# Seven block products in place of eight for the keys and values of past blocks 3 to 7

## The chip, the cores and the metric

The kernel runs on the 8 cores of one Trainium2 chip. No core speaks to another; each computes 256 of the 2048 output tokens. Time is device time in microseconds (us) of the slowest core, from the first to the last instruction with what the launch puts around them. The engines of a core are TensorE (PE, the matrix products), VectorE (DVE), ScalarE (ACT), GpSimd (POOL) and SyncE (SP, which here only starts transfers).

## The reference, cut to what matters

```python
h = rms_norm(x, attn_norm_g)                        # x: 2048 tokens x 1024
proj = h @ w_in                                     # 1024 x (7 x 512): q, k, v, rq, f, i, gate
od  = diff_attention(rms_norm(q), rms_norm(k), v)   # 4 heads of 2 maps, block-causal mask
orr = hgrn2_chunked(silu(rq), f, i)                 # gated recurrence
x   = x + concat(rms_norm(od), rms_norm(orr) * silu(gate)) @ w_out
y   = x + (silu(rms_norm(x) @ w_gate) * (rms_norm(x) @ w_up)) @ w_down
```

The change touches the second line, for the columns k and v.

## The kernel before

Each core gets the tokens as 8 blocks of 256: block 0 is its own, blocks 1 to 7 are what it may look back on (what lies ahead is masked). There are three stages: `project_own_and_keys` (stage 1), `mix_tokens` (attention and recurrence) and `feed_forward`.

A product in float32 is made as three products of rounded parts, high by high, high by low, low by high. So every tensor that PE multiplies is first split: ACT writes the high part (a copy that rounds), DVE the low part (source minus high part). The norm of x is applied behind the product: ACT squares x, POOL adds the squares up ("folds"), PE sums them over partitions (`sum_squares`), ACT and DVE make the reciprocal root.

Stage 1 before is a list of 38 units, each 128 tokens by 512 columns: 8 slabs of 128 by three matmuls of 512 columns, 24 in all. The units are K and V (keys, values) of all 8 blocks, two token tiles each, and Q, RQ and GATE of block 0. A key or query tile is then normed head by head (ACT square, DVE reduce, ACT root, DVE reciprocal and scale), turned by PE into PSUM two units later (`NORM_LAG`), split into `stage_hi` and `stage_lo` (`norm_high`, `norm_low`), and every second tile both are stored to device memory by four DMAs (`store_norms`), from where stage 2 loads them (`load_keys`). Values are scaled (ACT) and stored. Input weights and x come through a ring of buffers `raw` in pieces of 512 KB; each piece is one transfer, split by ACT and DVE. All DMAs but one small one are started by SP, in program order: what stands behind a waiting store waits too.

Stage 2 runs over 8 blocks of 16 slots (`quarter`). Per block PE makes a quarter of the F and I products in each slot (weights G_F and G_I), and beside it scores of the own queries against keys: 2 maps of 4 banks of 512 keys (`score`), one per slot. DVE masks a bank and takes its maximum (`mask_scores`, `maximum`), ACT makes the exponentials of a whole map (`exponentiate`), DVE weighs the two maps (`combine`), PE turns the weights (`mix_turned`) and multiplies the values. The first block of stage 2 begins with the F product of block 0, so stage 2 needs x of block 0 split, and G_F.

The order on each engine is written out in the program, one stream per engine with semaphores between them. No scheduler decides anything.

## Time and profile before

| what | value |
| --- | --- |
| time, median of 3 runs | 760.5 us (760.43 to 762.97) |
| the profiled execution: time | 761.8 us |
| its slowest core: span | 760.1 us (the eight: 751.2 to 760.1) |
| PE busy on that core | 739.3 us, 97% |
| DVE, ACT, POOL busy | 397.2, 350.8, 102.9 us |
| matmuls at stage 1 / whole stage 1 | first at 12.47 us, last at 244.92 us |

All times of single instructions are from the profiled execution's slowest core, counted from the start of its span. The share of busy time is a mean over stages, so what a change in stage 1 is worth has to be read from stage 1 and from its border to stage 2.

### The profile page before, as it was taken

The page shows a single profiled execution, that of the slowest core. Times are in us where ns is not written, and L with a number is a line of the kernel's source. Part 1 is how long each engine was busy: PE and PEld are TensorE (multiplying, and loading weights), DVE is VectorE, ACT ScalarE, POOL GpSimd, SP SyncE. Part 2 cuts the span into 40 slices and gives each one's busy share as a digit, 9 for nine tenths or more (in the row PEclk, how much of TensorE's full clock was granted, in tenths as well). Part 3 has the DMA queues.
Part 4 walks back from the last instruction along what each step waited for, and adds up shares of the span by engine and source line. Part 5 has one row for each costly group of instructions (what it writes and reads, how often), then busy time and mean ns, then how long its engine had stood idle before and what let it go on. Part 6 is the DMA issues. An engine that isn't in the chain of part 4 may idle for free.

```text
span 760.1 us, 11125 instructions; the slowest of 8 cores (751.2 to 760.1 us)
## 1 busy us (share of the span) xinstructions
PE 739.3 (97%) x4388; PEld 637.2 (84%) x4388; DVE 397.2 (52%) x613; ACT 350.8 (46%) x479; POOL 102.9 (14%) x94
## 2 busy tenths in 40 slices
PE   3999999999999999999999999999999999999998
PEld 2887898888888888989898989899788888888886
DVE  4563746374264346282836454453964564566441
ACT  5545645553424346263535353555753552345330
POOL 3200220232210970010211111000100000000000
PEclk9999999999999999999999999999999999889899
DMA  9376567555086837354553546282965756673801
GB/s 257 106 172 164 140 150 209 111 167 139 2 227 180 224 115 222 78 145 119 133 123 114 154 106 182 61 235 77 307 174 152 202 145 175 182 214 113 282 1 55
DMA packets 67731, 116.21 MB, mean 153 GB/s; under 512 B 5056, under 2 KB 32960, under 8 KB 67680
## 3 DMA queue, kind: packets, MB, share of 16 engines
q1 hardware_dynamic: 67632, 115.37, 55.2%
q8 instruction: 35, 0.57, 0.3%
q0 software_dynamic: 48, 0.13, 0.1%
q14 instruction: 16, 0.13, 0.1%
HBM read 99.76 MB, written 15.73 MB: 152 GB/s over the span
## 4 chain that ended last, share of the span: by engine, by line
PE 52%; DVE 1%; ACT 1%; issue 1%; ACTq 0%; DVEq 0%
PE ff_prod L1889 6%; PE ff_prod L1887 6%; PE ff_prod L1888 6%; PE ff_prod L1851 4%; PE ff_prod L1853 3%; PE ff_prod L1852 3%; PE mix_prod L1220 3%; PE mix_out L1288 3%; PE mix_prod L1221 3%; PE mix_prod L1222 2%; PE mix_prod L1227 2%; PE mix_prod L1229 2%; PE mix_prod L1228 2%; PE mix_state L1298 1%; PE mix_turned L1272 1%; PE mix_scores L1244 1%
## 5 line engine op out<-in xcount | busy, mean ns | idle before, releaser
L1652 DVE TENSOR_TENSOR ff_w_lo<-ff_raw,ff_w_hi 128x1024 fp32r<-128x1024 f32 x74 | 87.8, 1230 | 25.6 <-ACT ff_w_hi L1553 25.0
L1553 ACT ACTIVATE ff_w_hi<-ff_raw 128x1024 fp32r<-128x1024 f32 x74 | 73.4, 1053 | 24.0 <-PE ff_prod L1853 23.3
L1887 PE MATMUL ff_prod<-ff_w_hi,ff_h_hi 128*128 128x512 f32 (+1 forms) x192 | 75.0, 391 | 0.0
L1889 PE MATMUL ff_prod<-ff_w_hi,ff_h_lo 128*128 128x512 f32 (+1 forms) x192 | 74.6, 389 | 0.0
L1888 PE MATMUL ff_prod<-ff_w_lo,ff_h_hi 128*128 128x512 f32 (+1 forms) x192 | 74.4, 388 | 0.0
L1099 DVE CUSTOM_DVE_ANT_0 mix_expo<-mix_scores,mix_past_mask 128x512 f32<-128x512 f32 x48 | 33.1, 690 | 71.8 <-PE mix_scores L1245 71.8
L993 ACT ACTIVATE mix_wt<-mix_turned 128x512 f32<-128x512 f32 x32 | 19.2, 599 | 60.5 <-PE mix_turned L1272 60.4
L1889 PEld LDWEIGHTS ff_prod<-ff_w_hi,ff_h_lo 128*128 128x128 f32 x192 | 38.4, 200 | 6.7
L1888 PEld LDWEIGHTS ff_prod<-ff_w_lo,ff_h_hi 128*128 128x128 f32 x192 | 38.5, 201 | 6.6
L1887 PEld LDWEIGHTS ff_prod<-ff_w_hi,ff_h_hi 128*128 128x128 f32 x192 | 38.4, 200 | 6.5
L1099 DVE CUSTOM_DVE_ANT_0 mix_expo<-mix_scores,mix_own_mask 128x512 f32<-128x512 f32 x16 | 11.1, 691 | 51.3 <-PE mix_scores L1245 51.3
L1220 PE MATMUL mix_prod<-in_x_hi_past,in_w_b_hi 128*128 128x256 f32 x128 | 37.9, 296 | 0.0
L1220 PE MATMUL mix_prod<-in_x_hi_own,in_w_b_hi 128*128 128x256 f32 x128 | 37.6, 294 | 0.0
L1221 PE MATMUL mix_prod<-in_x_lo_own,in_w_b_hi 128*128 128x256 f32 x128 | 36.1, 282 | 0.0
L1221 PE MATMUL mix_prod<-in_x_lo_past,in_w_b_hi 128*128 128x256 f32 x128 | 36.1, 282 | 0.0
L1222 PE MATMUL mix_prod<-in_x_hi_past,in_w_b_lo 128*128 128x256 f32 x128 | 36.1, 282 | 0.0
L1222 PE MATMUL mix_prod<-in_x_hi_own,in_w_b_lo 128*128 128x256 f32 x128 | 36.1, 282 | 0.0
L1851 PE MATMUL ff_prod<-ff_w_hi,ff_f_hi 128*128 128x512 f32 x88 | 35.2, 400 | 0.0
L1853 PE MATMUL ff_prod<-ff_w_hi,ff_f_lo 128*128 128x512 f32 x88 | 35.1, 399 | 0.0
L1852 PE MATMUL ff_prod<-ff_w_lo,ff_f_hi 128*128 128x512 f32 x88 | 35.1, 399 | 0.0
L1576 ACT ACTIVATE ff_f_hi<-ff_turned 128x512 fp32r<-128x512 f32 (+1 forms) x12 | 6.2, 561 | 61.2 <-PE ff_turned L1842 61.2
L982 ACT ACTIVATE mix_expo<-mix_expo,all_neg_max 128x2048 f32<-128x2048 f32 x16 | 32.1, 2004 | 4.2 <-DVE all_neg_max L1108 4.1
(289 smaller groups left out, 1961.4 us busy)
## 6 DMA issues: line engine op xcount, KB each, us to landing
mix_keys<-keys SPq DMA_DIRECT2D x64, 256.0 KB, 4.7
...
```

The source lines that it names most:

```text
L1099: nc.vector.tensor_tensor_reduce(out=expo[:, m, n * BANK:(n + 1) * BANK], in0=scores[k % 2][:], in1=mask, scale=1.0, scalar=2 * MASKED, op ...
L1220: pe.matmul(dst, wh[:, c, feat], xh[:, c, :], start=c == 0, stop=False)
L1221: pe.matmul(dst, wh[:, c, feat], xl[:, c, :], start=False, stop=False)
L1222: last = pe.matmul(dst, wl[:, c, feat], xh[:, c, :], start=False, stop=c == KS - 1)
L1553: nc.scalar.activation(w_hi[i % SPLITS][:], raw[i % RING][:], ACT.Copy).then_inc(hi_made, 1)
L1652: nc.vector.tensor_tensor(w_lo[i % SPLITS][:], raw[i % RING][:], w_hi[i % SPLITS][:].bitcast(F32), ALU.subtract).then_inc(lo_made, 1)
L1851: pe.matmul(out[:], hi[:, k, tok], wh[:, cols], start=first, stop=False)
L1852: pe.matmul(out[:], hi[:, k, tok], wl[:, cols], start=False, stop=False)
L1853: last = pe.matmul(out[:], lo[:, k, tok], wh[:, cols], start=False, stop=final)
L1887: pe.matmul(out, h_hi[:, k + m, tok], wh[:, m, :], start=k + m == 0, stop=False)
L1888: pe.matmul(out, h_hi[:, k + m, tok], wl[:, m, :], start=False, stop=False)
L1889: last = pe.matmul(out, h_lo[:, k + m, tok], wh[:, m, :], start=False, stop=k + m == KS - 1)
```

## The change

**The products.** For blocks 3 to 7 the 256 x 1024 by 1024 x 1024 product (keys and values side by side) is seen as two by two blocks: tokens in two tiles, inputs in two halves of 512, columns keys and values. The eight block products become seven (`p1` to `p7`) of sums of the blocks, each 4 slabs by three matmuls, 12 of 512 columns. Some of the seven are added up in PSUM (p2 on p1, p4 on p7, p3 on p5), the others by DVE out of PSUM (`add_product`). The weight sums are made once, from pieces `pair` that hold matching quarters of all four weight blocks (`w_pair`, laid out by the host) and from `t3`; x sums are made per block by POOL (`combine_x`), and each of the seven left operands is split by ACT and DVE (`a_high`, `a_low`, 128 x 512 each). Blocks 0 to 2 stay as they were.

**The order.** All of block 0's products come first (K, Q, V, RQ, GATE), then blocks 1 and 2, then 7 products for each of blocks 3 to 7 in the order p1, p6, p7, p5, p2, p4, p3. Keys of block 3 to 7 come out of p2 and p4, values out of p5 and p3. Step n of the lists `works_at`, `TURNED`, `SUMMED_AFTER` says what each engine does beside job n; a low part `a_low` is made one step behind its high part. Since the buffers of x of block 0 are used for other left operands, x of block 0 is loaded and split a second time (`again`) at the end of stage 1 for stage 2. The weights G_I are loaded behind the first four key loads of stage 2 and split by ACT and DVE inside the first block of stage 2. The last key tile is turned, split and stored there too. In the first block of stage 2 the scores run banks 0 to 2 of both maps, then bank 3 of both. In `feed_forward` four weight transfers are issued earlier and x2's load waits for one more semaphore.

The diff, cut to its core (`@@` and unchanged helpers left out):

```diff
-    def weights(g, quarters=range(4)):
-        return [("w", g, k) for k in quarters]
-
...
+    jobs = [(g, 0, i) for g in (K, Q, V, RQ, GATE) for i in range(2)]
+    OWN = len(jobs)
+    jobs += [(g, b, i) for b in range(1, PLAIN + 1) for g in (V, K) for i in range(TT)]
+    FIRST = len(jobs)
+    SEVEN = range(PLAIN + 1, BLOCKS)
+    jobs += [(p, b, 0) for b in SEVEN for p in PRODUCTS]
...
+    def turned_after(n):
+
+        p, b, _ = jobs[n]
+        return n + (2 if n < OWN or (p == "p2" and b == BLOCKS - 1) else 3)
...
+    works_at[-1] = [("x", 0, 0), ("w", K, 0), ("w", K, 1), ("x", 0, 1), ("w", K, 2), ("w", K, 3)]
+    works_at[0] = [("w", Q, q) for q in range(4)]
+    works_at[1] = [("w", V, 0), ("w", V, 1)]
+    works_at[2] = [("w", V, 2), ("w", V, 3)]
+    works_at[4] = [("w", RQ, 0), ("w", RQ, 1)]
...
+    works_at[10] = [("pair", 0)]
+    works_at[11] = [("x", 2, 0), ("x", 2, 1)]
+    works_at[12] = [("pair", 1)]
+    works_at[13] = [("pair", 2)]
+    works_at[14] = [("sq", 3, 0), ("sq", 3, 1), ("pre", 3)]
+    works_at[15] = [("pair", 3), ("sq", 3, 2), ("a", 3, 0)]
+    works_at[16] = [("sq", 3, 3), ("t3", 0), ("t3", 1), ("a", 3, 1)]
+    works_at[17] = [("t3", 2), ("t3", 3), ("a", 3, 2)]
...
+    for pos, step in zip(range(3, NP), range(FIRST, FIRST + NP)):
+        works_at[step].append(("a", 3, pos))
+    for n in range(job(4, 0), N):
+        step = max(n - 6, (21, 22, 22, 23, 23, 24, 25)[n - job(4, 0)] if n < job(5, 0) else 0)
+        works_at[step].append(("a", jobs[n][1], (n - FIRST) % NP))
+    SUMMED_AFTER = {10: 1, 14: 2, 19: 3, job(3, 6): 4, **{job(b - 1, 5 if b == 5 else 4): b for b in range(5, BLOCKS)}}
+    ROOTS_AT = {0: 0, 10: 1, 14: 2, 20: 3, job(4, 0): 4, **{job(b - 1, 6): b for b in range(5, BLOCKS)}}
+    last = BLOCKS - 1
+    for n, work in enumerate([("w", G_F, 0), ("w", G_F, 1), ("w", G_F, 2), ("w", G_F, 3)]):
+        works_at[job(last, 1 + n)].append(work)
+    works_at[job(last, 6)].append(("again", 0))
+    works_at[N] += [("again", 1)]
+    works_at[N + 1] += [("w", G_I, k) for k in range(4)]
...
+                if step == 0:
+                    for k in range(2):
+                        wait_landed(pool, ("x", b, k))
+                    if b > SEVEN.start:
+                        pool.wait_ge(a_lo, a_index(b - 1, PRODUCTS.index("p5")) + 1)
+                    out = nc.gpsimd.tensor_tensor(s1_work, a21, a22, ALU.add)
+                elif step == 1:
+                    pool.wait_ge(gate_stored, 16 * CH)
+                    out = nc.gpsimd.tensor_tensor(s2_work, s1_work, a11, ALU.subtract)
+                elif step == 2:
+                    pool.wait_ge(sq_made, 4 * b + 2)
+                    out = nc.gpsimd.tensor_tensor(a21, a11, a21, ALU.subtract)
+                else:
+                    pool.wait_ge(a_lo, a_index(b, PRODUCTS.index("p2")) + 1)
+                    pool.wait_ge(sq_made, 4 * b + 4)
+                    out = nc.gpsimd.tensor_tensor(a12, a12, s2_work, ALU.subtract)
...
+            def a_high(work):
+                _, b, pos = work
+                k = a_index(b, pos)
+                if b > SEVEN.start:
+                    act.wait_ge(unit_done, job(b - 1, pos) + 1)
+                else:
+                    act.wait_ge(unit_done, FIRST if pos >= 3 else FIRST - 4)
+                if PRODUCTS[pos] in ("p5", "p7", "p6", "p3"):
+                    act.wait_ge(combined_x, 4 * (b - SEVEN.start) + {"p5": 1, "p6": 2, "p7": 3, "p3": 4}[PRODUCTS[pos]])
+                nc.scalar.activation(a_place(pos)[0], a_source(b, pos), ACT.Copy).then_inc(a_hi, 1)
...
+            def add_product(n, out, kept):
+
+                p, b, _ = jobs[n]
+                nc.vector.tensor_tensor(out, prod[bank_of(n)][:], kept, ALU.add).then_inc(added, 1)
+                dve.wait_ge(added, sum_of(b, p))
+                dve.sem_inc(prod_free[bank_of(n)], 1)
...
+                if n > FIRST and n - 2 in norm_jobs and n - 2 >= FIRST:
+                    norm_scale(n - 2)
+                if n > FIRST and jobs[n - 1][0] == "p2":
+                    norm_reduce(n - 1)
+                if n > FIRST:
+                    for work in works_at[n - 1]:
+                        if work[0] == "a":
+                            a_low(work)
+                for work in works_at[n]:
+                    if work[0] in ("x", "w", "again"):
+                        plain_low(work)
+                    elif work[0] == "pair":
+                        pair_low(work)
+                    elif work[0] == "t3":
+                        third_low(work)
+                    elif work[0] == "a" and n < FIRST:
+                        a_low(work)
+                if n in ROOTS_AT:
+                    x_reciprocals(ROOTS_AT[n])
+                if n < FIRST and n in TURNED:
+                    norm_low(dve, TURNED[n])
+                if n > FIRST and n - 1 in TURNED:
+                    norm_low(dve, TURNED[n - 1])
+                if n > FIRST and jobs[n - 1][0] == "p4":
+                    norm_reduce(n - 1)
+                if 0 <= n < N:
                     finish(n)
-                if n in roots_at:
-                    row_reciprocals(roots_at[n])
+                if n < FIRST and n in norm_jobs:
+                    norm_reduce(n)
+                    norm_scale(n)
+                if n in ROOTS_AT:
+                    row_reciprocals(ROOTS_AT[n])
...
+            def product(n):
+                p, b, _ = jobs[n]
+                pos = PRODUCTS.index(p)
+                wait_bank(n)
+                pe.wait_ge(a_lo, a_index(b, pos) + 1)
+                if b == SEVEN.start:
+                    pe.wait_ge(pair_lo, 2 * HALF if p == "p7" else HALF)
+                out, (ah, al), (bh, bl) = prod[bank_of(n)], a_place(pos), b_place(p)
+                for k in range(HALF):
+                    pe.matmul(out[:], ah[:, k, :], bh[:, k, :], start=k == 0 and p in ("p1", "p6", "p7", "p5"), stop=False, skip_group_check=True)
+                    pe.matmul(out[:], ah[:, k, :], bl[:, k, :], start=False, stop=False, skip_group_check=True)
+                    last = pe.matmul(out[:], al[:, k, :], bh[:, k, :], start=False, stop=k == HALF - 1, skip_group_check=True)
                 last.then_inc(unit_done, 1)
...
 
-            sp.wait_ge(*before.x_past_units)
+            sp.wait_ge(*before.b21_free)
+            sp.wait_ge(*before.queries_stored)
+            load_queries(0)
             for qt in range(TT):
                 sp.dma_start(own_mask[:, qt, TB:BANK], key_mask[:, TB:BANK]).then_inc(mask_in, 16)
             sp.dma_start(past_mask[:], key_mask[:, BANK:SEQ]).then_inc(mask_in, 16)
             sp.wait_ge(*before.most_keys_stored)
-            sp.wait_ge(*before.row_rstd_made)
-            load_queries(0)
-            for store in before.store_last_values[:TT]:
+            sp.wait_ge(*before.t4_free)
+            for k in range(K_RING):
+                load_keys(k)
+            before.load_last_weights()
+            for store in before.store_last_values:
                 store(sp)
             before.store_last_keys(sp)
-            sp.wait_ge(*before.splits)
-            for k in range(K_RING - 1):
+            for k in range(K_RING, KEY_BANKS + 2):
                 load_keys(k)
-            for store in before.store_last_values[TT:]:
-                store(sp)
-            load_keys(K_RING - 1)
```


**SP at the border of the stages.** First before: its stores and loads around the branch into stage 2 (`keys<-proj_stage` are the four stores of a key tile pair, `mix_keys<-keys` the loads of stage 2, `proj_raw<-in_w_in` loads of weights).

```order
L806 UNCONDITIONAL_BRANCH
L855 DMA mix_own_mask<-in_key_mask 128x256 x2
L856 DMA mix_past_mask<-in_key_mask 128x1536
L833 DMA mix_q_hl<-queries 128x512
L835 DMA mix_q_lh<-queries 64x512 x2
L261 DMA values<-all_rv 128x512 x2
L269 DMA keys<-proj_stage_hi 64x4x256 x2
L269 DMA keys<-proj_stage_lo 64x4x256 x2
L830 DMA mix_keys<-keys 128x512 x3
L261 DMA values<-all_gate 128x512 x2
L830 DMA mix_keys<-keys 128x512 x5
```

And of the changed kernel, the same place:

```order
L1205 UNCONDITIONAL_BRANCH
L1233 DMA mix_q_hl<-queries 128x512
L1235 DMA mix_q_lh<-queries 64x512 x2
L1258 DMA mix_own_mask<-in_key_mask 128x256 x2
L1259 DMA mix_past_mask<-in_key_mask 128x1536
L1230 DMA mix_keys<-keys 128x512 x4
L452 DMA proj_raw<-in_w_in 128x1024 x4
L395 DMA values<-all_rv 128x512 x2
L403 DMA keys<-proj_stage_hi 64x4x256 x2
L403 DMA keys<-proj_stage_lo 64x4x256 x2
L1230 DMA mix_keys<-keys 128x512 x4
```

The first four key loads now stand ahead of the last key stores, the four G_I weight loads and the last two value stores between them, and the other four key loads behind the last key stores.

**DVE at the end of stage 1.** Of the kernel before, from the last key tile (`L450` is `norm_low`, `L426` weights' low parts) to the first masks of stage 2 (`L1099`):

```order
L450 SCALAR_TENSOR_TENSOR proj_stage_lo<-proj_turned,proj_qk_gs,proj_stage_hi 128x4x128
L426 SCALAR_TENSOR_TENSOR in_w_a_lo<-proj_raw,in_w_a_hi 128x512 x4
L450 SCALAR_TENSOR_TENSOR proj_stage_lo<-proj_turned,proj_qk_gs,proj_stage_hi 128x4x128
L426 SCALAR_TENSOR_TENSOR in_w_a_lo<-proj_raw,in_w_a_hi 128x512 x4
L1052 UNCONDITIONAL_BRANCH
L1151 MEMSET mix_own_mask 128x64
```

And of the changed kernel, from the sum of the last norms of stage 1 on (names with their numbers) (`L753` adds a product, `L760` reduces and `L769`, `L772` scale a key tile, `L698` splits x of block 0 again, `L421` is `norm_low`, `L694` weights' low parts):

```order
L760 TENSOR_REDUCE proj_head_sum<-proj_norm0 128x8
L753 TENSOR_TENSOR all_gate<-proj_prod1,all_score 128x512
L769 RECIPROCAL proj_head_rrms<-proj_head_rms 128x8
L772 SCALAR_TENSOR_TENSOR proj_norm0<-proj_prod3,all_rstd,proj_head_rrms 128x512
L698 TENSOR_TENSOR in_x_lo_other<-proj_raw1,in_x_hi_other 128x1024
L760 TENSOR_REDUCE proj_head_sum<-all_state 128x8
L753 TENSOR_TENSOR all_rv<-proj_prod2,all_score 128x512
L769 RECIPROCAL proj_head_rrms<-proj_head_rms 128x8
L772 SCALAR_TENSOR_TENSOR all_state<-all_gate,all_rstd,proj_head_rrms 128x512
L698 TENSOR_TENSOR in_x_lo_other<-proj_raw2,in_x_hi_other 128x1024
L421 SCALAR_TENSOR_TENSOR proj_stage_lo<-proj_turned0,proj_qk_gs,proj_stage_hi 128x4x128
L1460 UNCONDITIONAL_BRANCH
```

Ahead of the branch into stage 2, where the weights G_I stood, now stand the last sums (p4, p3), block 7's two key tiles and both second splits of block 0's x, one on each side of the sum of p3.

**DVE in the first block of stage 2**, of the changed kernel (`L1507` masks a bank of scores, with its accumulator read behind it, `L694` makes low parts of G_I, `L1516` takes a map's maximum), from the last quarter of G_I on:

```order
L694 SCALAR_TENSOR_TENSOR in_w_a_lo<-proj_raw,in_w_a_hi 128x512 x2
L1507 ISA mix_expo,all_bank_max<-mix_scores,mix_past_mask 128x512
L1507 ISA all_bank_max 128x1
L1477 TENSOR_TENSOR mix_z<-mix_prod,in_rstd_bc 128x512
L1507 ISA mix_expo,all_bank_max<-mix_scores,mix_past_mask 128x512
L1507 ISA all_bank_max 128x1
L1516 TENSOR_REDUCE all_neg_max<-all_bank_max 128x1
L1507 ISA mix_expo,all_bank_max<-mix_scores,mix_past_mask 128x512
L1507 ISA all_bank_max 128x1
L1516 TENSOR_REDUCE all_neg_max<-all_bank_max 128x1
L1523 RECIPROCAL all_inv<-all_total 128x2
L1525 SCALAR_TENSOR_TENSOR all_ratio<-all_total,all_neg_lam,all_inv 128x1
```

The low parts of G_I stand between the masks of the first six banks (the earlier quarters above these rows in the same way); the two last banks, each with its maximum, come together at the end, and behind these rows follows the weighing of the maps. In the kernel before, a map's maximum stood behind its own four banks.

## Rows read from the trace of the kernel before

**Rows 1.** The page: busy time, and the chain that ended last.

```profile
PE 739.3 (97%) x4388; PEld 637.2 (84%) x4388; DVE 397.2 (52%) x613; ACT 350.8 (46%) x479; POOL 102.9 (14%) x94
PE 52%; DVE 1%; ACT 1%; issue 1%; ACTq 0%; DVEq 0%
```

**Rows 2.** Windows of 20 us: busy time (x instructions), granted clock, DMA share, GB/s.

```profile
220.00:240.00 20.00, 20.00 (x95) 16.50 (x95) 11.20 (x16) 9.38 (x16) 0.00 (x0) 1.00 0.54 164
```

**Rows 3.** Timeline of PE, stage 1's beginning: start, duration, idle before.

```profile
17.30 0.63 PE L596 MATMUL proj_prod<-in_w_a_hi,in_x_lo_own 128*128 128x512 f32 x1
17.73 0.60 PE L594 MATMUL proj_prod<-in_w_a_hi,in_x_hi_own 128*128 128x512 f32 x1
18.62 0.39 PE L594 MATMUL proj_prod<-in_w_a_hi,in_x_hi_own 128*128 128x512 f32 x1
18.85 0.40 PE L595 MATMUL proj_prod<-in_w_a_lo,in_x_hi_own 128*128 128x512 f32 x1
39.89 0.60 PE L548 MATMUL proj_turned<-all_ident,all_state 128*128 128x128 f32 x4
40.24 0.48 PE L573 MATMUL proj_prod<-proj_w_vhi,in_x_hi_own 128*128 128x512 f32 x1
```

**Rows 4.** Timeline of PE at its wait inside stage 1.

```profile
73.90 0.39 PE L575 MATMUL proj_prod<-in_w_b_hi,in_x_lo_own 128*128 128x512 f32 x1
76.41 0.47 PE L573 MATMUL proj_prod<-in_w_a_hi,proj_x_hi 128*128 128x512 f32 x1 [2.12 <-DVE proj_x_lo L420]
76.72 0.40 PE L574 MATMUL proj_prod<-in_w_a_lo,proj_x_hi 128*128 128x512 f32 x1
```

**Rows 5.** Timelines of SP and ACT around an early store of keys.

```profile
47.46 1.32 SPq L269 DMA_DIRECT2D keys<-proj_stage_hi  x2
48.82 2.00 SPq L269 DMA_DIRECT2D keys<-proj_stage_lo  x2
56.09 0.69 ACT L360 ACTIVATE proj_stage_hi<-proj_turned,proj_qk_gs 128x512 fp32r<-128x512 f32 x1 [5.27 <-DMA keys<-proj_stage_lo]
```

**Rows 6.** Groups by shape, 0 to 262 us: busy, mean ns of one, idle before.

```profile
L420 DVE TENSOR_TENSOR in_x_lo_past<-proj_raw,in_x_hi_past 128x1024 fp32r<-128x1024 f32 x6 | 8.6, 1435 | 6.6 <-ACT in_x_hi_past L334 6.3
L443 DVE RECIPROCAL in_rstd_bc<-proj_rms_bc 128x256 f32<-128x256 f32 x8 | 14.0, 1753 | 1.2
L461 DVE TENSOR_REDUCE proj_head_sum<-all_state 128x8 f32<-128x512 f32 x9 | 6.1, 676 | 0.9 <-DVE in_x_lo_past L420 0.2 <-DVE proj_x_lo L420 0.2
L477 DVE TENSOR_TENSOR all_rq<-proj_prod,in_rstd_bc 128x512 f32<-128x512 f32 x2 | 1.4, 678 | 0.0
L334 ACT ACTIVATE in_x_hi_past<-proj_raw 128x1024 fp32r<-128x1024 f32 x6 | 6.0, 1050 | 4.6 <-PE proj_prod L575 4.4 <-ACT all_rv L384 0.2
```

**Rows 7.** Timelines of POOL and DVE: the same operations beside each other and alone.

```profile
25.89 1.27 POOL L314 TENSOR_TENSOR all_attended<-all_attended 128x512 f32<-128x512 f32 x1 [6.53 <-ACT all_attended L326]
185.09 2.22 POOL L314 TENSOR_TENSOR all_attended<-all_attended 128x512 f32<-128x512 f32 x1 [15.26 <-ACT all_attended L326]
185.01 3.38 DVE L420 TENSOR_TENSOR proj_x_lo<-proj_raw,proj_x_hi 128x1024 fp32r<-128x1024 f32 x2
198.51 2.48 DVE L420 TENSOR_TENSOR in_x_lo_past<-proj_raw,in_x_hi_past 128x1024 fp32r<-128x1024 f32 x2 [5.28 <-ACT in_x_hi_past L334]
```

**Rows 8.** Timelines of PE and SP at the border of the stages.

```profile
245.15 0.28 PE L1220 MATMUL mix_prod<-in_x_hi_own,in_w_b_hi 128*128 128x256 f32 x1
241.17 2.75 SPq L269 DMA_DIRECT2D keys<-proj_stage_lo  x2
243.96 2.17 SPq L830 DMA_DIRECT2D mix_keys<-keys  x3
250.44 0.48 PE L1244 MATMUL mix_scores<-mix_keys,mix_q_hl 128*128 128x512 f32 x1 [0.82 <-issue]
```

**Rows 9.** Timelines of DVE and PE at the first block's weights.

```profile
268.51 2.35 DVE L1120 SCALAR_TENSOR_TENSOR mix_expo<-mix_expo,all_ratio 128x2048 f32<-128x2048 f32 x1
270.92 0.62 PE L1272 MATMUL mix_turned<-all_ident,mix_expo 128*128 128x128 f32 x3
```

991 lines of the change are left out of this document (636 added, 355 removed).

## The prediction

> **What bounds the kernel now.** I read the page first: PE is busy 97% of the span, and in the chain that ended last PE has 52% where no other engine has more than 1% [rows 1]. So time is saved only by taking matmuls away or by taking PE's waits away, and lost only where PE comes to wait. Next the windows: inside stage 1 a stretch of 20 us has PE busy for all 20 at the full clock, with DVE at 11 and ACT at 9 [rows 2]. So stage 1 is PE's, and the other engines have about half of it to spare. Then PE's timeline. Matmuls of 512 columns start 0.23 apart in the steady state, but 0.43 apart in the first microseconds of the stage [rows 3]. Turning a key tile takes 0.35 until the next matmul [rows 3]. There is one long idle, 2.12 us for the low part of a past x [rows 4]. At the border stage 2 starts without a wait 0.23 behind the stage's last matmul, and the first score waits 0.82 [rows 8]. The first weights are turned at 270.92, that is 25.8 behind the border, 0.06 behind the end of `combine` on DVE [rows 9].
>
> **What goes.** Five blocks lose 96 - 84 = 12 matmuls each, 60 in all, at 0.23 in a stage that PE bounds: -13.8. The idle of 2.12 goes: it is a wait for the x of a past block, and in the new order x of block 1 is asked for while RQ is still multiplied and used only behind GATE: -2.1. If that x came late all the same, 0.
>
> **What the stage's beginning adds.** All of block 0 comes first, so weights V, Q, RQ and GATE are wanted in one go. ACT splits them in its queue, and in that queue stands `norm_high` of Q, which waits for the stores of block 0's keys. Now such a store holds ACT from its first issue at 47.46 until 56.09, 8.6 us [rows 5]. In the new order the first issue falls at about 45.4, so ACT goes on at 54.0 and RQ's third weight quarter is split at about 58.3; PE is there at 57.1. I take +1.2; from below 0 (the store lands earlier), from above 4 (the 5.27 that ACT waited for it [rows 5] less one split).
>
> **What blocks 3 to 7 add.** PE needs 84 x 0.23 = 19.3 a block, two turns 0.7 and a sum of squares, about 21. DVE: 7 low parts of 128 x 512 at 0.62 (half of the 1.24 that one of 128 x 1024 takes alone [rows 7]) 4.3; 5 sums out of PSUM at 0.68 [rows 6] 3.4; two key tiles, each a reduce of 0.68 [rows 6] and two more like it and a small one, 4.4; the row reciprocal 1.75 [rows 6] and releases: 14 to 15. ACT: 7 high parts, 4 squares, 7 copies or scalings of 128 x 512 at 0.69 [rows 5] 12.4, roots 1.3: 13.7. POOL: 4 sums of x at 1.27 [rows 7], 7 folds at half of that width, 9.5 to 10. None reaches 21, so in the steady blocks these cost nothing: PE's products cover them, and the nearest, a key tile's turn three products behind p4, has by my walk 0.75 us to spare. If that cover goes, each microsecond DVE is late costs one, five times over. Block 3 is not steady: before it DVE makes the weight sums (4 times 6 operations, then 4 of t3) and the first low parts, and the low part of its p4 comes late: +1.3, from 0 to 6 (all of one row reciprocal and six small operations ahead of it).
>
> **The border.** This is where the change pays. Before, x of block 0 was kept. Now it is split again, and DVE's order holds it behind the last sums: the first half's low part stands behind p4's sum (its high part on ACT behind p4's square), the second half's behind the sum of p3, the last product, because ACT scales p3's values first. From p3's last matmul: DVE still finishes half 0 and the reduce of p4 (to +1.6), adds p3 at 0.68, ACT scales at 0.69, splits high at 1.05 [rows 6], DVE low at 1.24: with the semaphores between them +6.0. One of the key tiles' turns lies inside it (0.4), so +5.6. From below 3 (half 0 done in time), from above 8 (1.435 as the mean of a low part [rows 6], a collision more).
>
> In the first block of stage 2 three more things come. (a) The fifth key load stands behind the last key store on SP. That store waits for the last tile's turn in slot 1, its high and its low part, about +6.8 behind the border; the store's four issues take 3.3 to 4.1 [rows 5, 8]; then a load, 6.5 from issue to use (243.96 to 250.44 [rows 8]). That is +17 against a fifth score due at +12.4. With the quicker of the stores and a load that lands sooner, +15. So PE waits 2 to 5 there. (b) The four quarters of G_I are split between the masks, due in slot 8. (c) Both maps' maxima come together behind the eighth bank, so two exponentials and `combine` (2.35 [rows 9]) stand in a row behind it, where before one exponential was hidden behind the second map's scores. By my walk the first weights are turned 30.5 behind the border, against 25.8 now; 0.4 of it is the moved turn's own work: +4.3, from +2.5 (keys land soon) to +7.
>
> **The rest at nothing.** Extra transfers (eight weight pairs and two halves of x, 5 MB) lie under products: DMA is at 0.54 in a steady stretch [rows 2]. If they were not hidden, each 512 KB piece late costs its landing once. The earlier transfers of `feed_forward` have no PE wait to remove: 0 to -0.5.
>
> **Sum.** -13.8 - 2.1 + 1.2 + 1.3 + 5.6 + 4.3 = -3.5. Against the profiled execution, 761.8: 758.3. It lies 1.3 above the median of 760.5, so I predict 757.0.
>
> **Rivals.** *The border is mostly hidden.* If half 0 is split in time and the store of keys issues in 3 and lands in 4, the border costs 3 + 2.5 instead of 9.9, and with RQ and block 3 at 0: -13.8 - 2.1 + 5.5 = -10.4, 750.1; with RQ and block 3 as I take them, 752.6. For it: ACT and DVE are idle half of the stage. Against: each step of the walk is a chain, where idle shares do not help. I count 752 as this case.
>
> *DVE and POOL shut each other out* (slower). Beside DVE's low part POOL's sum took 2.22 instead of 1.27, and DVE's two low parts took 3.38 instead of 2.48 [rows 7]. POOL was at such work for about 5 us a block and idle in the rest (14% busy over the span [rows 1]); it will now run 10 of 21 us beside 4.3 us of DVE operations of just this kind. If each of a block's 7 low parts waits out a whole POOL sum, DVE gets 7 x 1.27 = 8.9 more: 24 against PE's 21, +3 a block, +15 over five: 772 with the other terms. It decides from 6 us a block on; a loss of 2 a block gives 767. Against: the measured loss was 0.9 for two, which is 3 a block, inside the 6 to spare. The Trainium skill (SBUF — State Buffer, "Who interferes with whom") states that a VectorE operation with two SBUF inputs and a GpSimd operation that reads SBUF exclude each other for a whole instruction. By that rule 4.3 and 10 would still fit into 21 one behind the other, but with the wrong order at the tight turn PE would wait; these rows, where both got longer but neither by the other's whole length, agree in part.
>
> *PE restarts slowly.* Behind an idle of 6 us the first dozen matmuls could run 0.43 apart as at the start [rows 3]: 12 x 0.2 = +2.4, 759.4. Against: behind 2.12 idle the next start was 0.31 on, not 0.43 [rows 4]. No row shows 6.
>
> **Numbers.** Forecast 0.55, its own range 754 to 761; border hidden 0.18; DVE and POOL 0.12; slow restart 0.15. About 0.5%, 3.8 us, is what a measurement of this kernel tells from no change. Under 756.7 lie the hidden border and some 0.25 of the forecast: 0.43. Over 764.3 lie the collisions and little else: 0.14. Between: 0.43. For 8 in 10 the range goes from 751.5 (most of the hidden border) to 765 (the forecast with its upper bounds at RQ and block 3).
>
> **What would show it.** Right: stage 1's matmuls 60 fewer at the same pace; no idle at the first past block; an idle of about 6 between the last product and the first F product, released by the second low part of x; an idle of 2 to 5 at the fifth score; first weights turned about 30 behind the border. Wrong: a PE wait in each of blocks 4 to 7 for a low part or a bank (then DVE bounds them); an idle border of under 3; stage 2's first matmuls twice as far apart as its later ones.

## The result, and the profile after

The changed kernel takes 777.4 us (median of 4 runs, 775.6 to 779.4), beside 761.0 us (760.4 to 763.0) for the kernel before on the same chip: a ratio of 1.0177 [1.0117, 1.0237]. It is slower by 16.4 us. In some executions, of both kernels and in the experiments, two or four cores are granted a lower clock than the others and run 10 us or more longer: such cores are left out of the stretches below where it falls into them, ratios marked * take in such executions, and one run has no others. I had predicted 757.0, with 751.5 to 765.0 as the range, so the prediction was wrong, and in its sign. The profiled execution took 776.5; its slowest core spans 774.8.

The page after, the lines that answer to [rows 1] (busy time with its share and instructions; the chain that ended last):

```profile
PE 732.6 (95%) x4328; PEld 629.6 (81%) x4328; DVE 460.2 (59%) x693; ACT 375.8 (48%) x544; POOL 143.0 (18%) x134
PE 47%; DVE 1%; ACT 1%; issue 0%; ACTq 0%; DVEq 0%
```

The 60 matmuls are gone (4388 to 4328), but PE's share fell from 97% to 95%. What PE waited for, on the same core from 20 to 290 us (engine, operation, line, releaser: total, times, longest):

```profile
PE proj_prod L970 <- DVE in_x_hi_other L709: 6.5, 1, 6.5
PE mix_prod L1647 <- DVE in_x_lo_other L698: 5.7, 1, 5.7
PE mix_scores L1671 <- DMA mix_keys<-keys: 3.2, 1, 3.2
PE proj_turned L432 <- DVE proj_norm L772: 2.2, 1, 2.2
PE mix_prod L1647 <- DVE in_x_lo_mine L1466: 1.7, 1, 1.7
PE mix_turned L1699 <- DVE mix_expo L1528: 1.5, 1, 1.5
PE proj_prod L970 <- DVEq L755: 1.2, 1, 1.2
PE proj_sums L884 <- POOL proj_folded_sq L486: 0.7, 1, 0.7
```

These are 22.7 us of waits, where the kernel before, on its slowest core, had two, 2.12 [rows 4] and 0.82 [rows 8]. Each has its place in the order: the first product of block 3 (`p1`), the border (5.7 and 2.2), the fifth score, block 1's x in stage 2, the first weights.

**Block 3.** PE's timeline at `p1` (start, duration, idle before it): 

```profile
128.88 0.77 PE L970 MATMUL proj_prod<-in_w_b_hi,in_x_hi_other 128*128 128x512 f32 x1 [6.47 <-DVE in_x_hi_other L709]
129.44 0.63 PE L971 MATMUL proj_prod<-in_w_b_hi,in_x_hi_other 128*128 128x512 f32 x1
132.85 0.51 PE L970 MATMUL proj_prod<-in_w_b_hi,in_x_hi_other 128*128 128x512 f32 x1
```

Behind the idle, ten matmuls start 0.43 apart (0.56, then 0.43, at last 0.35), and from 133.20 on 0.23 again: 2.0 us more. What DVE did ahead of `p1` (L725 sums the last weight pair, L729 its low parts, L709 the low part that PE waits for), and what POOL did beside it (L505 a sum of block 3's x; L520 one sum of a weight pair, the first row that of the pair before):

```profile
118.53 4.84 DVE L725 SCALAR_TENSOR_TENSOR proj_raw<-proj_raw 128x512 f32<-128x512 f32 x3
123.30 1.75 DVE L729 TENSOR_TENSOR in_w_a_lo<-proj_raw,in_w_a_lo 128x512 fp32r<-128x512 f32 x1
124.97 1.21 DVE L729 TENSOR_TENSOR in_w_b_lo<-proj_raw,in_w_b_lo 128x512 fp32r<-128x512 f32 x1
126.10 1.21 DVE L729 TENSOR_TENSOR proj_t<-proj_raw,proj_t 128x512 fp32r<-128x512 f32 x1
127.58 1.19 DVE L709 TENSOR_TENSOR in_x_hi_other<-proj_raw,in_x_hi_other 128x512 fp32r<-128x512 f32 x1 [0.28 <-DVE proj_t L729]
```

```profile
109.17 1.30 POOL L520 TENSOR_TENSOR all_k_tok<-in_rstd_bc,proj_raw 128x512 f32<-128x512 f32 x1 [6.51 <-DVE in_rstd_bc L725]
121.22 1.61 POOL L505 TENSOR_TENSOR proj_raw<-proj_raw 128x512 f32<-128x512 f32 x1
122.79 1.72 POOL L520 TENSOR_TENSOR all_gate<-proj_raw 128x512 f32<-128x512 f32 x1
```

DVE runs from 118.53 to 128.77 with one gap of 0.28. (The 6.47 is the longest of the eight cores' waits here; the others wait 4.0 to 6.1.) The pair before it, with little beside it, took 0.68 for each low part; here they take 1.75, 1.21 and 1.21, and POOL's sums 1.61 and 1.72 in place of 1.30.

**The steady blocks** cost what was forecast. Windows (busy time of PE, PEld, DVE, ACT, POOL, with instructions; clock; DMA share; GB/s) and the first matmul of `p1` in blocks 5 and 6:

```profile
180.00:200.00 20.00, 20.00 (x95) 16.55 (x94) 16.92 (x23) 11.47 (x22) 11.51 (x11) 1.00 0.41 133
```

```profile
176.24 0.39 PE L970 MATMUL proj_prod<-in_w_b_hi,in_x_hi_other 128*128 128x512 f32 x1
197.16 0.39 PE L970 MATMUL proj_prod<-in_w_b_hi,in_x_hi_other 128*128 128x512 f32 x1
```

A block takes 20.92, and PE has no idle in it. DVE is at 16.92 of 20, ACT at 11.47, POOL at 11.51.

**The border**, PE, then DVE (L694 low parts of the last quarter of G_F, L753 adds p4 and p3, L698 the two low parts of x of block 0), then ACT (the high parts of that x):

```profile
240.46 0.66 PE L432 MATMUL proj_turned<-all_ident,proj_norm 128*128 128x128 f32 x4 [2.18 <-DVE proj_norm L772]
246.83 0.55 PE L1647 MATMUL mix_prod<-in_x_hi_other,in_w_b_hi 128*128 128x256 f32 x1 [5.72 <-DVE in_x_lo_other L698]
```

```profile
236.35 1.42 DVE L694 SCALAR_TENSOR_TENSOR in_w_b_lo<-proj_raw,in_w_b_hi 128x512 fp32r<-128x512 f32 x2 [2.08 <-ACT in_w_b_hi L555]
238.51 0.68 DVE L753 TENSOR_TENSOR all_gate<-proj_prod,all_score 128x512 f32<-128x512 f32 x1
241.01 1.23 DVE L698 TENSOR_TENSOR in_x_lo_other<-proj_raw,in_x_hi_other 128x1024 fp32r<-128x1024 f32 x1 [0.61 <-ACT in_x_hi_other L558]
242.98 0.68 DVE L753 TENSOR_TENSOR all_rv<-proj_prod,all_score 128x512 f32<-128x512 f32 x1
245.46 1.23 DVE L698 TENSOR_TENSOR in_x_lo_other<-proj_raw,in_x_hi_other 128x1024 fp32r<-128x1024 f32 x1 [0.59 <-ACT in_x_hi_other L558]
```

```profile
239.94 1.04 ACT L558 ACTIVATE in_x_hi_other<-proj_raw 128x1024 fp32r<-128x1024 f32 x1
244.38 1.04 ACT L558 ACTIVATE in_x_hi_other<-proj_raw 128x1024 fp32r<-128x1024 f32 x1
```

PE's last product ends at 238.28 (240.46 less 2.18), and stage 2 starts 8.5 later, in place of 0.23 [rows 8]. DVE came late to p4's sum: it had been idle for 2.08, until ACT had made the high part of G_F's last quarter, and made its low part first. Then 24 F matmuls run 0.21 apart in place of 0.12: 2.2 us more.

**The first block of stage 2.** SP around the last key stores and the loads behind them, and PE at the fifth score and the first weights:

```profile
256.39 1.31 SPq L403 DMA_DIRECT2D keys<-proj_stage_hi  x2
259.57 4.53 SPq L1230 DMA_DIRECT2D mix_keys<-keys  x4
```

```profile
265.16 0.50 PE L1671 MATMUL mix_scores<-mix_keys,mix_q_hl 128*128 128x512 f32 x1 [3.23 <-DMA mix_keys<-keys]
280.03 0.55 PE L1699 MATMUL mix_turned<-all_ident,mix_expo 128*128 128x128 f32 x3 [1.51 <-DVE mix_expo L1528]
```

The weights are turned 33.2 behind stage 2's first matmul, where it was 25.8 [rows 8, 9]. After the 3.23, too, matmuls run at half the pace (starts at 267.47, 267.68, 267.89, 268.32, 268.75): up to 269.60 that is 1.5 us. At last, block 1's low part on DVE, and the first of POOL's masks, which wait for the last low part of G_I and run beside it until 286:

```profile
279.89 3.12 DVE L1466 TENSOR_TENSOR in_x_lo_mine<-all_rv,in_x_hi_mine 128x1024 fp32r<-128x1024 f32 x1
```

```profile
268.08 0.53 POOL L1030 MEMSET mix_whole<- 128x512 f32 x1 [23.40 <-DVE in_w_a_lo L694]
```

**The sum, on this core:** waits 22.7, slow pace 2.0 + 2.2 + 1.5 = 5.7, matmuls -13.8, the waits of before -2.9: +11.7, beside a difference of spans of 14.7 (774.8 less 760.1). Behind 290 us PE's waits in stage 2 come to 1.5 more than before. Another 2.4 lies in `feed_forward`, and that is the granted clock and not the change. From that stage's first large product to the span's end, the windows of cores 0 and 6 of this execution, and of core 5 of the run "All four at once" below (the clock is the last but two):

```profile
545.65:774.82 229.17, 224.86 (x1004) 188.63 (x1004) 125.27 (x134) 94.21 (x114) 2.42 (x1) 0.91 0.50 159
545.32:765.77 220.45, 216.15 (x1004) 180.95 (x1004) 124.98 (x134) 93.97 (x114) 2.40 (x1) 0.96 0.50 165
548.93:764.02 215.09, 210.66 (x1004) 175.98 (x1004) 125.01 (x134) 93.93 (x114) 2.40 (x1) 1.00 0.52 170
```

The same 1004 matmuls take 229.2 at 0.91, 220.4 at 0.96 and 215.1 at 1.00; the slowest core of the kernel before had 226.8 at 0.92. The waits and this clock together are 0.9 more than the difference of spans; that is not assigned.

### The profile page after: what moved, and what is told of

The parts are those of the page before. It is cut to its first block and busy times, and to the rows that moved or that the text cites. A ratio compares the mean times of both kernels' runs of the same rounds, so it can differ in the third digit from the quotient of the medians.

```text
span 774.8 us, 11415 instructions; the slowest of 8 cores (762.2 to 774.8 us)
## 1 busy us (share of the span) xinstructions
PE 732.6 (95%) x4328; PEld 629.6 (81%) x4328; DVE 460.2 (59%) x693; ACT 375.8 (48%) x544; POOL 143.0 (18%) x134
## 5 line engine op out<-in xcount | busy, mean ns | idle before, releaser
L1507 DVE CUSTOM_DVE_ANT_0 mix_expo<-mix_scores,mix_past_mask 128x512 f32<-128x512 f32 x48 | 33.1, 691 | 69.4 <-PE mix_scores L1672 69.1
L1647 PE MATMUL mix_prod<-in_x_hi_other,in_w_b_hi 128*128 128x256 f32 x128 | 39.2, 306 | 5.7 <-DVE in_x_lo_other L698 5.7
L1647 PE MATMUL mix_prod<-in_x_hi_mine,in_w_b_hi 128*128 128x256 f32 x128 | 37.8, 295 | 1.7 <-DVE in_x_lo_mine L1466 1.7
L1507 DVE CUSTOM_DVE_ANT_0 mix_expo<-mix_scores,mix_own_mask 128x512 f32<-128x512 f32 x16 | 11.1, 692 | 47.1 <-PE mix_scores L1672 46.9
L1649 PE MATMUL mix_prod<-in_x_hi_other,in_w_b_lo 128*128 128x256 f32 x128 | 37.5, 293 | 0.0
L1648 PE MATMUL mix_prod<-in_x_lo_other,in_w_b_hi 128*128 128x256 f32 x128 | 37.5, 293 | 0.0
L1649 PE MATMUL mix_prod<-in_x_hi_mine,in_w_b_lo 128*128 128x256 f32 x128 | 36.1, 282 | 0.0
L1648 PE MATMUL mix_prod<-in_x_lo_mine,in_w_b_hi 128*128 128x256 f32 x128 | 36.1, 282 | 0.0
L1386 ACT ACTIVATE mix_expo<-mix_expo,all_neg_max 128x2048 f32<-128x2048 f32 x16 | 32.1, 2004 | 3.9 <-DVE all_neg_max L1516 3.8
```

The costliest lines, as they stand in the source:

```text
L1507: nc.vector.tensor_tensor_reduce(out=expo[:, m, n * BANK:(n + 1) * BANK], in0=scores[k % 2][:], in1=mask, scale=1.0, scalar=2 * MASKED, op ...
L1647: pe.matmul(dst, wh[:, c, feat], xh[:, c, :], start=c == 0, stop=False)
L1648: pe.matmul(dst, wh[:, c, feat], xl[:, c, :], start=False, stop=False)
L1649: last = pe.matmul(dst, wl[:, c, feat], xh[:, c, :], start=False, stop=c == KS - 1)
```

## The experiments

The theory after the result: PE is no longer the bound at three places. At block 3 DVE's weight-pair work is, made longer by POOL beside it; at the border the chain from p4 to the second low part; in stage 2's first block the key loads and the weights behind them. The rival: PE's half pace behind an idle is the loss. The runs were made on several chips, on which the kernel before itself took 748 to 765; so each ratio is to the kernel before on its own chip, and stretches are medians over the cores of the profiled execution (the sum is the median of the cores' sums).

| run | ratio to before | first product to `p1` | `p1` to stage 2 | stage 2's start to first weights turned | sum |
| --- | --- | --- | --- | --- | --- |
| before | 1 | | | 25.2 | 254.4 |
| changed | 1.0177 [1.0117, 1.0237] | 116.4 | 117.9 | 32.7 | 267.3 |
| changed, again | 1.0187 [1.0153, 1.0221] | 116.8 | 117.9 | 33.5 | 268.0 |
| PE kept warm | 1.0168 [1.0128, 1.0207] | 116.9 | 117.9 | 32.5 | 267.0 |
| splits early | 1.0174 [1.0139, 1.0209] | 116.4 | 114.9 | 35.3 | 267.2 |
| no POOL sums in block 3 | 1.0127 [1.0047, 1.0208] | 112.8 | 118.7 | 32.3 | 263.7 |
| splits early, keys ahead | 1.0194* [1.0093, 1.0295] | 116.3 | 114.9 | 33.2 | 264.9 |
| the same, masks early | 1.0200* [1.0087, 1.0312] | 116.5 | 114.9 | 37.6 | 269.7 |
| weight pair early | 1.0333* [1.0235, 1.0432] | 114.8 | 123.0 | 34.0 | 271.6 |
| border free | none | 116.3 | 112.4 | 38.3 | 267.1 |
| border free, keys ahead | 1.0146 [1.0096, 1.0197] | 116.3 | 112.4 | 37.1 | 265.9 |
| all four | 1.0219 [1.0182, 1.0257] | 114.2 | 117.4 | 36.1 | 268.7 |
| border free, thin G_I loads | 1.0085 [1.0056, 1.0113] | 116.3 | 112.3 | 32.0 | 260.7 |
| the same, no POOL sums | 1.0068 [1.0037, 1.0100] | 113.5 | 113.1 | 32.1 | 258.8 |

Most of the ratios' intervals overlap, so it is mainly the stretches that tell these kernels apart.

**The changed kernel again**, with nothing edited.

> The changed kernel once more, unaltered, so that the runs beside it on the same chip have it to stand against. Expected: 1.0 to 2.0% slower than the kernel before; on the slowest core PE waits 4 to 6.5 us at block 3's first product, about 8 us between the last product and stage 2, 2.4 to 4.8 us at the fifth score.

It took 777.9, a ratio of 1.0187 [1.0153, 1.0221]. The same waits stand in the same places: on core 0 6.0 at `p1`, 2.2 and 5.4 at the border, 4.2 at the fifth score. Over the eight cores `p1` waits 4.0 to 6.1 and the fifth score 2.4 to 4.2; on the slowest, core 3, they are 4.0 and 3.4. The loss is repeatable.

**PE kept warm.** Small matmuls without use run while PE would wait, so that only the pace changes (24 at block 3, 30 at the border):

```diff
+                if n == FIRST:
+                    for k in range(24):
+                        pe.matmul(prod[bank_of(n)][:], r_b11[:, 0, 0:P], r_b11[:, k % HALF, :], start=True, stop=True, skip_group_check=True)
...
+            for k in range(22):
+                pe.matmul(sums[:, 0:P], s.ident[:], s.ones[:], start=True, stop=True)
```

> Added: 24 matmuls of 512 columns on PE ahead of its wait at block 3's first product, and 30 small ones between the last product and stage 2, whose results nothing reads. The waits themselves stay. Theory A (PE's clock falls in an idle and comes back late): the 10 matmuls behind the first wait start 0.23 apart instead of 0.43 and stage 2's first 24 start 0.12 apart instead of 0.21; block 3's first product then ends 2 us earlier and the first score comes 2 us earlier behind the border: 3 to 4.5 us less in all. Theory B (these first matmuls are slow for another reason, as late operands): the pace stays 0.43 and 0.21, and the time does not fall or rises a little.

The pace came back at both places:

```profile
127.29 0.50 PE L973 MATMUL proj_prod<-in_w_b_hi,in_x_hi_other 128*128 128x512 f32 x1 [0.69 <-DVE in_x_hi_other L709]
127.62 0.39 PE L974 MATMUL proj_prod<-in_w_b_hi,in_x_hi_other 128*128 128x512 f32 x1
144.80 0.47 PE L973 MATMUL proj_prod<-proj_t,in_x_lo_mine 128*128 128x512 f32 x1 [1.35 <-issue]
```

At the border the F matmuls start 0.12 apart again. Yet `p1` to stage 2 is 117.9 as before, and the time is 777.1, beside 777.9 for the changed kernel again on this chip. What PE gained at `p1` it waited for later in block 3 (the 1.35, on six of the eight cores). Of the 2.2 gained at the border 1.0 is left at the first weights (32.5, beside 33.5): the fifth score waits 4.3 in place of 3.7, and comes 16.9 behind the border in place of 18.3 (medians). In all 1.0 of the sum came back (267.0, beside 268.0). So the half pace is real, but most of it ran in time in which PE would have waited for DVE or for the keys, and as the main cause the rival is out. Behind the fifth score the half pace stayed, so its 1.5 there is not tested.

**Splits early.** Both second splits of block 0's x one product sooner:

```diff
-    works_at[job(last, 6)].append(("again", 0))
-    works_at[N] += [("again", 1)]
+    works_at[job(last, 5)].append(("again", 0))
+    works_at[job(last, 6)].append(("again", 1))
```

> Changed: both second splits of block 0's x stand one step earlier on SP, ACT and DVE, so the second half's is ahead of p3's sum and p3's values instead of behind them. Theory A (the border is the chain p4's sum, first half, p3's sum, values, second half on DVE and ACT): stage 2 begins 5 to 6 us behind the last product's end instead of 8.5, and the time falls by 2.5 to 3.5 us. Theory B (DVE and ACT are simply full there, with G_F to split as well): the end of the queue moves little, stage 2 begins 7.5 to 8.5 behind, the time falls by under 1 us.

The border's idle went from 7.9 to 4.9 (3.6 at the turn, 1.3 at the split), and stage 2 starts 3.0 sooner after `p1`. The fifth score's wait rose to 5.3 (to 6.8 on core 1, with 1.3 more at a later score), and the sum is 267.2: all given back beside the 267.3 of the changed kernel, nearly all beside the 268.0 of its second execution on this chip.

**No POOL sums in block 3.** POOL's four sums of block 3 run on one column, so the outputs that rest on block 3 are not the reference's:

```diff
+                if b == SEVEN.start:
+                    a11, a12, a21, a22, *thin = (t[:, :, 0:1] for t in (a11, a12, a21, a22, *thin))
```

> Left out: POOL's four sums of x for block 3 work on one column of each slab instead of 128, so block 3's keys and values come out wrong; one small fill at the start is added; every wait stays as in the changed kernel. Theory A (DVE was slowed by POOL beside it): DVE's three scalings of the last weight pair take 2.3 us together instead of 4.84, the three low parts behind them 0.68 each instead of 1.2 to 1.75, and PE's wait at block 3's first product falls from 6.5 us to 1 to 2.5; that product begins 114 us or less behind the first matmul instead of 116.5. Theory B (DVE simply has too much in its queue there): durations shrink little, the wait stays over 4.5 us.

DVE ahead of `p1`, the same operations as above:

```profile
118.46 3.41 DVE L732 SCALAR_TENSOR_TENSOR proj_raw<-proj_raw 128x512 f32<-128x512 f32 x3
121.80 0.68 DVE L736 TENSOR_TENSOR in_w_a_lo<-proj_raw,in_w_a_lo 128x512 fp32r<-128x512 f32 x1
122.40 0.68 DVE L736 TENSOR_TENSOR in_w_b_lo<-proj_raw,in_w_b_lo 128x512 fp32r<-128x512 f32 x1
123.00 0.68 DVE L736 TENSOR_TENSOR proj_t<-proj_raw,proj_t 128x512 fp32r<-128x512 f32 x1
123.95 0.86 DVE L716 TENSOR_TENSOR in_x_hi_other<-proj_raw,in_x_hi_other 128x512 fp32r<-128x512 f32 x1 [0.28 <-DVE proj_t L736]
```

The five rows are 6.31 in place of 10.20, 3.9 less (the three sums of the pair 3.41, where I had expected 2.3), and `p1` comes 3.6 sooner (112.8 in place of 116.4) with a wait of 2.6, on all eight cores, in place of 6.5; no half pace follows. Of the 6.5, then, 3.9 is the collision and 2.6 is DVE's work itself. Of the 3.6, 0.8 is lost again up to the border, though the 2.0 of half pace is gone too: on all cores later products of block 3 now wait, for 1.8 to 3.4 in all. The sum is 3.6 lower (263.7).

**Splits early and keys ahead; the same with masks early.** The last four key loads are split by the store: those of the fifth and sixth score stand ahead of the last key stores. Then POOL's masks wait for the F weights in place of G_I's (`expo` moved to another place of memory for it):

```diff
-            before.store_last_keys(sp)
             for k in range(K_RING, KEY_BANKS + 2):
                 load_keys(k)
+            before.store_last_keys(sp)
```

```diff
-            pool.wait_ge(*before.splits)
+            pool.wait_ge(*before.forget_splits)
```

> The second splits one step earlier, as in the run before, and the fifth and sixth key loads issued ahead of the last key stores instead of behind them. Theory A (what the earlier split won at the border was given back at the fifth score, because its load stands behind the stores): the wait at the fifth score falls from 5 to 7 us to under 1; stage 2 begins as early as with the earlier splits alone (231 to 232 us behind the first matmul), and the first weights are turned 29 to 32 behind that instead of 35: 3 to 5 us less than the changed kernel. Theory B (the first weights are held by G_I's splits and the two exponentials anyway): the wait goes but the weights are still turned 34 to 36 behind.

> As the run with both of these, and POOL makes the level masks of the recurrence from the beginning of stage 2 on instead of behind G_I's splits (their memory is placed elsewhere for it). Theory A (the 1.7 us wait for block 1's x low part is POOL's masks running beside DVE's split, 3.1 us instead of 1.4): the wait goes, 1.5 to 2 us less between the first weights and feed_forward. Rival: the masks now run beside G_I's low parts on DVE and slow those, so the first weights are turned 1 to 3 us later and nothing is won.

With keys ahead the first weights come 30.4 to 31.5 behind stage 2's start on three cores and 35.0 to 38.2 on three others, where PE waits longer for keys (3.5 to 6.3 in all, beside 0 to 2.2); the sum, 264.9, is 2.4 better. With masks early block 1's low part takes 1.31 in place of 3.12, so that collision is shown too, and its wait of 1.7 is gone, but PE waits 4.7 for the low part of G_I, and the first weights come at 37.6. A net loss.

**Weight pair early.** Block 3's last weight pair is formed a product earlier, and a row reciprocal is moved behind it:

```diff
-    works_at[14] = [("sq", 3, 0), ("sq", 3, 1), ("pre", 3)]
-    works_at[15] = [("pair", 3), ("sq", 3, 2), ("a", 3, 0)]
+    works_at[14] = [("pair", 3), ("sq", 3, 0), ("sq", 3, 1), ("pre", 3)]
+    works_at[15] = [("sq", 3, 2), ("a", 3, 0)]
...
```

> The changed kernel with two pieces of work of the first stage in another order, the computation as it was: block 3's pair of input weights is formed a product earlier (step 14 in place of 15), and the row reciprocals of block 2, which VectorE worked off at step 14, stand at step 17. Theory (VectorE's weight-pair work reaches block 3's first product p1 late, since GpSimd's four sums run beside its scalings and lengthen them): the wait of 6.47 us ahead of p1 falls to 1 to 3, the slow pace after it (10 matmuls 0.43 apart) goes with it, the stretch from the first product of all to p1 falls from 116.5 to 111 to 113; of that 3 to 5 us, 1 to 2 are lost again up to the border, whose chain does not move; in all 0 to 4 us, 773 to 777. Rival (p1 waits for the last squares or sums themselves, whatever the place of the pair): the wait stays at 5 to 6.5 and the time at 777.

`p1` came 1.6 sooner, not 3.5 to 5.5, and up to stage 2 it lost 5.1. DVE was done with the pair at 120.0 (its low parts at 0.68). But then `p1`'s own high part came late, at 123.50 on ACT behind a square that waits for POOL's folds, and its low part took 1.79 beside POOL's sums; POOL was late for the next product too. PE (core 4) and POOL:

```profile
126.12 0.50 PE L972 MATMUL proj_prod<-in_w_b_hi,in_x_hi_other 128*128 128x512 f32 x1 [4.32 <-issue]
132.50 0.47 PE L972 MATMUL proj_prod<-in_w_b_lo,in_x_hi_other 128*128 128x512 f32 x1 [1.80 <-issue]
```

```profile
122.83 1.29 POOL L499 TENSOR_TENSOR all_attended<-proj_raw 128x512 f32<-128x512 f32 x1
```

POOL's first sum for block 3 now starts at 122.83 behind the folds, in place of 118.14, so the second product waits 1.80 and blocks 3 and 4 run late. My expectation was wrong: one place was cleared and the next chain, ACT's squares and POOL's folds and sums, took its place.

**Border free, without and with keys ahead.** Both splits stand at product 5 of the last block, the norm turn at the border moves into stage 2's slot 1, and the last one, which stood there, to slot 2:

```diff
+    works_at[job(last, 5)] += [("again", 0), ("again", 1)]
...
+                        before.turn_norm_before(pe)
```

> The changed kernel with the border from stage 1 to stage 2 worked differently, the computation as it was: both splits of block 0's inputs that stage 2 begins with stand at the last block's product 5 (they stood at product 6 and behind the last one), and the last two norm turns of block 7 on TensorE are moved from the border into slots 1 and 2 of stage 2's first block. Theory (the border's 8 us are a chain on VectorE and ScalarE, which can be covered, but what stage 2's first scores wait for then comes to stand in front): the turn's 2.2 and the split's 5.7 us of idle fall to 0 to 2, the 24 slow matmuls behind them go, first product to stage 2's first product falls from 234 to 226 to 229; but the fifth score, which waits for the last key loads, waits 6 to 10 us in place of 3.2, since the loads start no earlier; net 0 to 4 us gained, 773 to 777. Rival (the key loads start earlier too, as stage 1 ends earlier): the fifth score's wait stays near 3 and 6 to 8 us are gained, 769 to 771.

> As the run on the border alone, and the loads of the last key blocks are issued ahead of the stores of the last keys on the DMA queue's engine. Theory (what the border gives is then held by the DMA queue's order): the fifth score's wait falls by 2 to 5 us against the run on the border alone, and the time to 768 to 773. Rival (the loads wait for transfers, not for their issue, as the queues are busy at the border): the wait is the same within 1 us, or moves on to the next scores, and the time is that of the run on the border alone.

The border's wait is 3.1, and stage 2 starts 5.5 sooner behind `p1` (112.4), as the theory has it. The first weights come 5.6 later: the sum is 267.1. In part this is the edit's own doing: with the last turn a slot later the last key store, and so the loads behind it, are issued later too (on core 6 10.6 behind the border in place of 8.3). With keys ahead, where the fifth and sixth loads no longer stand behind that store, the sum is 265.9 (its ratio, 1.0146, is the lowest of the kernels that do the whole computation, and still above 1). Most of the wait moves on rather than going away, on core 6 to a score and G_I:

```profile
239.53 0.55 PE L1647 MATMUL mix_prod<-in_x_hi_other,in_w_b_hi 128*128 128x256 f32 x1 [3.05 <-DVE in_x_lo_other L697]
257.43 0.50 PE L1671 MATMUL mix_scores<-mix_keys,mix_q_hl 128*128 128x512 f32 x1 [2.17 <-DMA mix_keys<-keys]
262.17 0.47 PE L1654 MATMUL mix_prod<-in_w_a_hi,in_x_hi_other 128*128 128x512 f32 x1 [2.11 <-DVE in_w_a_lo L693]
```

**All four at once**: pair early, splits early, norm turns in stage 2, keys ahead.

> All of it together: the weight pair a product earlier, the splits at product 5, the two norm turns inside stage 2, the key loads ahead of the stores. If the 17 us lost are the sum of block 3's wait (6.5 and 2 of slow pace), the border (8 and 2) and the first block of stage 2 (4 to 7), the time falls to 758 to 765, at or just below the kernel before. Rival (each gain is given back at the next chain, as in the runs that shortened one wait alone): 768 to 775.

The sum is 268.7 and the ratio 1.0219: the rival. It does not beat the kernel before. The weight pair early brings its own loss along: without it the sum was 265.9.

**Thin G_I loads.** On top of the border free and keys ahead, only a quarter of G_I's bytes is moved, so the recurrence is computed with other weights:

```diff
+                if piece[:2] == ("w", G_I):
+                    dst, src = dst[:, 0:1, 0:256], src[:, 0:1, 0:256]
```

> The kernel of the run with splits early, norm turns moved and key loads ahead, and of each 512 KB transfer of the G_I weights only a quarter (128 KB) is made; the splits and products of G_I run on what lay in the buffer otherwise, so that the recurrence is computed with other weights. Theory (with the border free, stage 2's first block is held by transfers: the queues are full from 225 to 275 us, and G_I's 2 MB stand in it): DMA's share between 250 and 265 us falls from 1.0 to about 0.7, the key waits of 4 us go, the stretch from stage 2's first product to its first turned weights falls from 33 to 38.5 to 27 to 31, and the whole by 5 to 8 us against that run (which took 766). Rival (the loads wait for their place in the queue's order and for released buffers, not for bytes): the stretch stays within 2 us.

> As the run with thin G_I transfers, and GpSimd's four sums of block 3 on one column only (block 3's keys and values come out wrong): all three costs that the earlier runs named are lightened at once. If these three are the whole of what stood against the saving, the first product of all to stage 2's first product takes 223 to 226 us (before: 230.6), the next stretch 27 to 31 (before: 25.2), and the time is 0 to 6 us below the kernel before on the same chip. Rival (each gain is given back at the next chain): no lower than the run with thin transfers alone, still 5 us or more above the kernel before.

Thin loads bring the first weights to 32.0 (37.1 without), the sum to 260.7 (265.9 without). On five of the eight cores no score waits for keys any more. Windows of core 6, with full loads and then with thin ones (the DMA share is the last but one):

```profile
240.00:255.00 15.00, 15.00 (x100) 14.56 (x99) 9.75 (x26) 6.43 (x11) 0.96 (x1) 0.82 0.98 309
255.00:265.00 10.00, 5.72 (x27) 4.41 (x26) 7.73 (x16) 5.60 (x9) 2.79 (x2) 0.88 0.70 214
```

```profile
240.00:255.00 15.00, 14.09 (x97) 13.51 (x98) 11.64 (x29) 8.07 (x13) 0.95 (x1) 0.89 0.95 261
255.00:265.00 10.00, 7.45 (x35) 6.03 (x34) 7.17 (x16) 5.31 (x8) 4.42 (x2) 0.83 0.75 189
```

So the bytes of G_I do hold the first block, as the theory says, but the 32.0 is short of the 27 to 31 it asked for (in all 0.6% by the ratios, about 4.6 us, with intervals that overlap), and DMA's share stayed about where it was (0.95 and 0.75, in place of 0.98 and 0.70). With POOL's sums thin as well the sum is 258.8 and the ratio 1.0068 [1.0037, 1.0100]: 8.5 of the 12.9 lost in these stretches are found, and the kernel is still slower than before. Neither side of the last expectation holds: in the stretches the gains did add, by 1.9 (the two ratios do not tell them apart), and the three did not make up the whole. What holds the first weights at 32 with the loads thin (on core 6 a wait of 2.6 for G_I's low part and 0.7 for the weighing of the maps) no run took away, so 4.4 of the 12.9 stay open.

## Why the prediction was wrong

**Matmuls saved (-13.8): right.** The steady block is 20.92 as worked out ("about 21"), without idle. Of the thirty low parts from 145 us on twenty took 0.69 and ten 1.0 to 1.8, in the mean 0.93 in place of 0.62, so DVE is at 16.92 of 20 and not at 14 to 15 of 21: the reserve was eaten but held, but for one wait of 1.2 in block 4. That is the collision rival's mechanism, but not in the place where I had priced it.

**Block 1's x (-2.1):** the wait is gone (0.2 is left). **RQ (+1.2):** nothing. ACT waited 3.39 for the key store, where [rows 5] had 5.27, and PE did not wait.

**Block 3 (+1.3, 0 to 6): the first step that failed.** I put the wait at p4, with DVE's weight-sum work at the durations of operations alone, and let the collision of [rows 7] count only in the steady blocks. It came at p1: 6.47, of which 3.9 is collision (no POOL sums) and 2.6 DVE's own work, and 2.0 of half pace behind it. So it was the wait and its size that the term had wrong: a wait at another product, and 8.5 where 6 was the upper bound. The Trainium skill (SBUF — State Buffer, "Who interferes with whom") says that a VectorE operation with two SBUF inputs and a GpSimd one that reads SBUF exclude each other for a whole instruction. By that rule the two engines' work could only stand one behind the other: 6.3 of DVE's (its rows without POOL's sums) and 7.4 of POOL's (an estimate: four sums at 1.30, three folds at 0.73) would need 13.7 us. Both were through in 10.6, from 118.14, where POOL's first sum starts, to 128.77. So the trace agrees in part: each lengthens the other, DVE's five rows by 3.9 and POOL's seven operations to 9.0, but less than full exclusion would.

**The border (+5.6, 3 to 8): too small.** It was 7.9, and 8.5 from the last product in place of 6.0. My walk began with DVE having only half 0 and a reduce to finish; when p3 ended DVE still had p4's sum (238.51) and a key tile to scale ahead of the first low part (241.01), since the high part of half 0 stood on ACT behind p4's square (239.94). The split of G_F's last quarter, which held DVE until 237.8, was not in the walk. "Idle shares do not help a chain" was the right argument; the chain was 2.5 longer.

**Stage 2's first block (+4.3): too small.** It was 7.4 on this core (33.2 in place of 25.8). The fifth score's wait of 3.23 was forecast (2 to 5), but the score came 18.3 behind the border (265.16 less 246.83) where my walk had 15 to 17. What was left out is the half pace: 2.2 at the border, of which 1.4 reached the fifth score (18.3 and 16.9 without it, medians of the run kept warm and its neighbour), and 1.5 behind that score.

**Rest at nothing: missed by 1.7.** Block 1's low part on DVE beside POOL's masks, which in the changed order wait for G_I. Among the transfers I had counted weight pairs and x; that G_I's 2 MB now move in stage 2's first block has no term in the sum, and with a quarter of them ("Thin G_I loads") the first weights came 5.1 sooner.

**The slow restart (a rival at 0.15)** did take place: three times, behind 6.47, 5.72 and 3.23, and not behind 2.12 [rows 4]. It makes 5.7 us of the profile, but keeping the pace behind the first two gave at most 1.0 of the sum, as the chains of DVE and SP set the time.

Between the two profiled executions the difference is +14.7, so the sum of -3.5 misses by 18.2: block 3 7.2 (6.47 + 2.0 less 1.3), border 2.3, first block 3.1, block 1's x 1.7, and 1.9 of small waits (1.2 and 0.7), less RQ's 1.2, make 15.0. The clock in `feed_forward` adds 2.4 and stage 2's waits behind 290 us 1.5, 0.7 more than the miss; that is not assigned.
